# A two-layer transformer block on one Trainium2 core: 28 first expert matmuls ahead instead of 22, 18 of them beside the routing, and fewer subtractions on GpSimd

**Profile.** The page is one execution under the profiler, slowest core; times in us unless marked ns, Lnnn a source line. Parts: engine busy times, 40 slices in busy tenths (PEclk is TensorE's granted clock), DMA queues, the critical chain, the costliest instruction groups (busy, mean ns, idle before and its releaser), DMA issues.

```text
span 2999.8 us, 47347 instructions
## 1 busy us (share of the span) xinstructions
PE 2484.6 (83%) x18966; PEld 2238.8 (75%) x18966; DVE 2057.5 (69%) x3380; ACT 1257.9 (42%) x2061; POOL 792.9 (26%) x420
## 2 busy tenths in 40 slices
PE   1996656779999999986656799999999978767786
PEld 1994346779999999965556789999999858656785
DVE  7867378976666666675587966666666674556974
ACT  1234122554545545533314455454454434435323
POOL 1440035731112112062146611111121250012220
PEclk9998867889999999998878799999999989878898
DMA  7550222236666666643322246566666435222200
GB/s 282 196 211 22 84 75 81 99 115 221 213 211 213 220 214 214 216 167 112 113 70 99 71 173 221 211 217 221 221 215 221 170 126 171 84 102 91 99 1 15
DMA packets 64473, 455.99 MB, mean 152 GB/s; under 512 B 7136, under 2 KB 7264, under 8 KB 10752
## 3 DMA queue, kind: packets, MB, share of 16 engines
q1 hardware_dynamic: 60464, 438.40, 41.3%
q0 software_dynamic: 3792, 14.57, 1.4%
HBM read 451.89 MB, written 1.05 MB: 151 GB/s over the span
## 4 chain that ended last, share of the span: by engine, by line
PE 64%; DVE 22%; issue 6%; ACT 4%; POOL 2%; DMA 1%; PEldq 0%; PEld 0%; POOLq 0%; DVEq 0%; ACTq 0%
PE PS L285 64%; DVE HT L1422 2%; DVE Wt L1325 1%; POOL LO L518 1%; DVE TMP L1348 1%; DVE Wt L1337 1%; DVE Y L2132 1%; DVE h_part L484 1%; POOL Wt L1298 1%; DVE TMP L323 1%; DVE Wt L1220 1%; DVE Wt L1213 1%; DVE Wt L1210 1%; ACT HI L506 1%; DVE SM L868 1%
## 5 line engine op out<-in xcount | busy, mean ns | idle before, releaser
L285 PE MATMUL PS<-h_part,HI 128*128 128x256 f32 x5376 | 1046.8, 296 | 121.0 <-POOL LO L518 69.8
L285 PEld LDWEIGHTS PS<-h_part,HI 128*128 128x128 f32 x5376 | 905.1, 203 | 143.4 <-POOL LO L518 72.1
L285 PE MATMUL PS<-h_part,LO 128*128 128x256 f32 x2688 | 787.0, 293 | 0.0
L285 PEld LDWEIGHTS PS<-h_part,LO 128*128 128x128 f32 x2688 | 545.2, 203 | 0.0
L1356 POOL TENSOR_TENSOR TMP<-TMP,gT 128x512 f16<-128x512 f16 x192 | 228.2, 1188 | 957.6 <-DVE TMP L1348 957.6
L1402 ACT CAST HI<-ring 128x1024 fp32r<-128x1024 f32 x256 | 268.3, 1049 | 209.8 <-PE PS L285 209.8
L285 PE MATMUL PS<-HI,Ch 128*128 128x512 f32 x1024 | 339.0, 412 | 16.8 <-DVE Cl L1426 16.8
L1539 DVE TENSOR_TENSOR LO<-ring,HI 128x1024 fp32r<-128x1024 f32 x212 | 259.5, 1224 | 120.9 <-ACT HI L1402 116.1
L1527 DVE TENSOR_TENSOR LO<-ring,HI 128x1024 fp32r<-128x1024 f32 x212 | 259.6, 1225 | 118.6 <-ACT HI L1078 118.6
L285 PE MATMUL PS<-LO,Ch 128*128 128x512 f32 x1024 | 315.9, 390 | 0.0
L285 PE MATMUL PS<-HI,Cl 128*128 128x512 f32 x1024 | 315.5, 389 | 0.0
(11 more groups left out here) (357 smaller groups left out, 3751.9 us busy)
## 6 DMA issues: line engine op xcount, KB each, us to landing
ring<-w_uv SPq DMA_DIRECT2D x212, 1024.0 KB, 4.9
ring<-w_ada SPq DMA_DIRECT2D x48, 1024.0 KB, 6.0
ring<-w_ad SPq DMA_DIRECT2D x24, 1024.0 KB, 5.1
ring<-w_up SPq DMA_DIRECT2D x22, 1024.0 KB, 4.8
ring<-w_down SPq DMA_DIRECT2D x22, 1024.0 KB, 4.9
ring<-w_abin SPq DMA_DIRECT2D x16, 1024.0 KB, 4.9
ring<-w_wq SPq DMA_DIRECT2D x16, 1024.0 KB, 4.9
ring<-w_min SPq DMA_DIRECT2D x16, 1024.0 KB, 4.8
```

Source lines behind the costliest of these rows:

```text
L285: return pe.matmul(out, lhsT, rhs, start=start, stop=stop)
```

**Old kernel.**

| | us |
|---|---|
| median of 3 runs | 3000.64 (2997.36 to 3002.18) |
| the profiled execution | 3001.16 |
| its span, first to last instruction | 2999.8 |
| PE busy | 2484.6 (83%) |
| DVE busy | 2057.5 (69%) |
| ACT busy | 1257.9 (42%) |
| POOL busy | 792.9 (26%) |
| mean granted clock | 0.919 |

**Reference program.**

```
q = (h @ wq).reshape(n, 8, 2, 128)
s = einsum('nhpd,hpkd->nhpk', q, keys)          # 8 heads, 2 halves, 128 keys each
top_s, top_i = top_k(s, 16)
cand_s = top_s[:, :, 0, :, None] + top_s[:, :, 1, None, :]
best_s, best_pos = top_k(cand_s, 16)            # idx: the 16 best pairs of keys
gate = softmax(best_s)
act = gelu(einsum('nd,nhkd->nhk', h, u_tab[idx]))
out = einsum('nhk,nhkd->nd', gate * act, v_tab[idx])
```

**Patch.**

`LEAD` goes to 28 and a new `LEAD_ROUTE` = 18 says how many of them run beside the routing.

- The 18 get buffers of their own (`lead_hi`, `lead_lo`, two halves each). Head h casts steps 2h and 2h + 1 on ACT after its score copy; the low part of 2h is POOL's, after the DVE has reached head h's second top 16, that of 2h + 1 is DVE's, after that top 16. PE runs `pe_up(2h - 2)` and `pe_up(2h - 1)` behind the scores of head h. Steps 14 to 17 follow after the last head.
- The other ten go with the even groups q of the first gates, and their low parts are DVE's.
- POOL makes no more rows: `FIRST_ROWS` gives 13 groups to ACT and 19 to DVE.
- The low parts of the drain's v move from POOL to DVE, between L1422 and L1426 of the line numbers before.
- wq and up items alternate in the stream. The loop has 100 steps, the drain 28.
- The routing's tiles lie in an arena that is closed before W and the rows are allocated. Gelu results have 30 places instead of 24.

The core of the diff:

```diff
-LEAD = 22
+LEAD = 28
+LEAD_ROUTE = 18
...
-    out, extra = [(f"up{layer}", n) for n in range(LEAD // 2)], list(extra)
+    out, extra = [(f"keys{layer}", 0), (f"wq{layer}", 0)], list(extra)
+    for n in range(LEAD // 2):
+        if n < 7:
+            out.append((f"wq{layer}", n + 1))
+        out.append((f"up{layer}", n))
...
-    FIRST_ROWS = ["act" if q % 4 == 2 else "pool" if q % 8 in (1, 4, 7) else "dve" for q in range(NG)]
+    FIRST_ROWS = ["act" if q % 5 in (1, 3) else "dve" for q in range(NG)]
...
-            if s < 2:
-                act.wait_ge(*group.at(2 * HEADS - 2))
-            elif s < 4:
+            if LEAD_ROUTE <= s < LEAD_ROUTE + 2:
                 act.wait_ge(*group.at(2 * HEADS))
-            elif s < LEAD:
-                act.wait_ge(*up_d.at(s - 3))
-            elif s < LEAD + 2:
-                act.wait_ge(*up_d.at(LEAD))
-            else:
+            elif s >= 2:
                 act.wait_ge(*up_d.at(s - 1))
...
+        def lead_lo(eng, j):
+            h, l = u_at(j)
+            eng.wait_ge(*u_hi.at(j + 1))
+            if j % 2:
+                eng.wait_ge(*u_lo.at(j // 2 + 1))
+            t = eng.tensor_tensor(l, half(up_, j // 2, j % 2), h.bitcast(F), ALU.subtract)
...
+        LEAD_AT = {q: range(LEAD_ROUTE + q // 2, LEAD_ROUTE + q // 2 + int(q % 2 == 0 and LEAD_ROUTE + q // 2 < LEAD + 2))
+                   for q in range(NG)}
...
                 t.then_inc(s_mm.up(), 1)
-            for j in LEAD_AT["after"]:
-                pe_lead(j)
+                if h:
+                    pe_up(2 * h - 2)
+                    pe_up(2 * h - 1)
+            for j in range(2 * HEADS - 2, LEAD_ROUTE - 1):
+                pe_up(j)
...
+                for j in (2 * h, 2 * h + 1):
+                    if h:
+                        act_gelu(j - 2)
+                    act_lead_hi(j)
+            for j in range(2 * HEADS, LEAD_ROUTE):
+                act_gelu(j - 2)
+                act_lead_hi(j)
+            act_gelu(LEAD_ROUTE - 2)
...
+                pool.wait_ge(*second_top[h])
+                lead_lo(pool, 2 * h)
                 if h == HEADS - 1:
+                    for j in range(2 * HEADS, LEAD_ROUTE, 2):
+                        lead_lo(pool, j)
...
-        def dve_gated(s):
+        def dve_gated(s, between=lambda: None):
...
+            between()
             dve.wait_ge(*c_hi.at(s + 1))
...
-                    dve_gated(s)
+                    if s == N0:
+                        dve_last_v(0)
+                        dve_last_v(1)
+                    dve_gated(s, lambda: dve_last_v(s + 2 - N0))
```

More of the change, by code:

```diff
@@ L1004, in peer @@
         CHs = [(ar.get("Ch", 256, dt=R), ar.get("Cl", 256, dt=R)) for _ in range(2)]
-        more = [ar.get("gelu", 256) for _ in range(LEAD - 12)]
+        more = [ar.get("gelu", 256) for _ in range(10)]
         wq, up_, uv, down_, keys = (f"{x}{layer}" for x in ("wq", "up", "uv", "down", "keys"))
-        at = [0]
+        route_ar = Arena()
+        Lh, Ll = route_ar.get("lead_hi", 2048, dt=R), route_ar.get("lead_lo", 2048, dt=R)
         def tp(n):
-            at[0] += n
-            return Wt[:, at[0] - n:at[0]]
+            return route_ar.get("route", n)
         kc_ = tp(2048)
@@ L1025, in peer @@
         order = ([GR[:, 256 * i:256 * i + 256] for i in range(4)] + [LN[:, 256 * i:256 * i + 256] for i in range(8)]
-                 + more + [HT[:, 512 + 256 * i:768 + 256 * i] for i in range(2)])
+                 + more + [HT[:, 512 + 256 * i:768 + 256 * i] for i in range(6)]
+                 + [TMP[:, 1280 + 256 * i:1536 + 256 * i] for i in range(2)])
         NGS = len(order)
@@ L1163, in pe_route @@
                 t.then_inc(sg["best_turned"].up(), 1)
-            for j in LEAD_AT["routed"]:
-                pe_lead(j)
+            pe_up(LEAD_ROUTE - 1)
         def act_route():
@@ L1255, in dve_route @@
                 dve.wait_ge(*d.now())
+                second_top.append(d.now())
                 o = h * 16
@@ L1273, in dve_route @@
             dve.tensor_tensor(e3, b3, b3[:, :, 0:1].to_broadcast([128, 16, 16]), ALU.subtract).then_inc(exps_.up(), 1)
+            for j in range(2 * HEADS + 1, LEAD_ROUTE, 2):
+                lead_lo(dve, j)
             dve.wait_ge(*mx_in.at(1))
@@ L1461, in pe_experts @@
                 pe_gates(q)
-            for j in LEAD_AT["rest"]:
-                pe_lead(j)
             for s in range(128):
@@ L1486, in act_experts @@
                 act_gates(q)
-            for j in LEAD_AT["rest"]:
-                act_lead(j)
             act_u(LEAD, uv, 0, 0)
@@ L1554, in pool_experts @@
             pool.wait_ge(*g_lo.at(1))
-            for q in range(NG):
-                if FIRST_ROWS[q] == "pool":
-                    pool_rows(q)
-                for j in LEAD_AT[q]:
-                    pool_lead(j)
-            for j in LEAD_AT["rest"]:
-                pool_lead(j)
             pool_cols(NG)
@@ L1603, in build @@
     peer(0, mod0[:, 32:40], mod0[:, 24:32], mod0[:, 40:48],
-         [lambda n=n: dve_ada("ada1", n, CR[:, :], mod1) for n in range(24)] + [dve_cond, lambda: None],
-         (99, pool_cond), (103, act_cond))
+         [lambda n=n: dve_ada("ada1", n, CR[:, :], mod1) for n in range(24)] + [dve_cond],
+         (97, pool_cond), (100, act_cond))
     ar = Arena()
```

115 lines of the change are left out of this document (37 added, 78 removed).

**Predicted.** PE bounds the loop; much of DVE's first-gates time is standing behind POOL. Per layer: routing +6, first gates -39.7, loop -33.7, drain +20.1, sum -47.3; -94.6 for both from 3001.16 gives 2906 us, range 2878 to 2946.

**After the run.** Faster: a run takes 3.4% less time than it did.

| | before | with the change |
|---|---|---|
| median of the runs | 3001.03 us (2997.36 to 3002.18, 4 runs) | 2897.39 us (2896.04 to 2898.62, 4 runs) |
| the profiled execution | 3001.16 | 2897.6 |
| span | 2999.8 | 2896.3 |

The ratio is 0.9657, with a 95% interval of 0.964 to 0.9673. The forecast was 2906 us, so it was 8.6 us (0.3%) too high.

What follows compares the result with a forecast made beforehand.

Steps and rivals of the forecast that it cites:

- First gates: Stage before the loop: without POOL beside DVE it falls from 119.7 to 80 us, 39.7 us less a layer.
- Loop: Six of ten steps without gates leave the loop at 5.62 us each: 33.7 us less a layer.
- Drain: Six more steps after the loop at 3.35 us each: 20.1 us more a layer.
- ring: Drain step: product, Ch on ACT, cast, low part on DVE, Cl, next product, none overlapping, 3.35 us.
- rival D: Drain at PE's pace, 2.75 us a step: 17 us a layer less, 2873 us; chance 0.08.
- it would be 10 us more: Upper bound for the drain, were each hand-over between DVE and ACT 0.1 us longer.
- Routing, heads: Routing's heads: added work and blocking offset by less waiting, only the first head pays its low part; +1.5 us a layer.
- Routing, tail: Routing's end: two POOL subtractions delay the last multiplication by 2.1 to 4.3 us; +4.5 us a layer in all.
- Rival A: Routing: PE's short rests keep it at the lower clock, 22.2 us a head, 3028 us; chance 0.06.
- B: First gates: DVE's long durations are its own, not POOL's doing; 2992 us; chance 0.03.
- C: First gates come to 92 us as ACT and DVE wait for leads, heads cost more; 2948 us; chance 0.18.
- A clock near 1.00 in the routing: Sign that the forecast is right: PE's granted clock in the routing, 0.76 before, comes near 1.00.

Runs made afterwards that it cites:

- experiment 2: The changed kernel with the low parts of the drain's v back on POOL: 2899.37 us, ratio 0.9664.
- experiment 3: The changed kernel with DVE making the low part of the drain's next v, cast one step earlier: 2858.96 us, ratio 0.9525.
- experiment 1: The changed kernel with 60 unused POOL subtractions of 128x512 added at the start of each layer's first gates: 2988.1 us (single run).

**Why the prediction came out as it did.**

- **First gates, the term that was mis-sized.** Predicted 80 us, measured 75.7; twice 4.3 is 8.6, nearly the whole error of the forecast, since the other stages' errors (+0.6, -0.4 and -0.5) nearly cancel. The mechanism was right (DVE's rows at 1.22 us, ACT fullest, coupled to DVE). What failed is "69 + 6 + 5 = 80", the 5 us for the end, "last copies, cast and low part before the loop". The measured stage is ACT's busy 69.6 and its waits of 5.9, and nothing stands on top: the end's copies were among the 32 of the sum, its two casts (1.99 us from 600.19) are inside the 69.6, and DVE makes the low part while ACT casts on. The 6 us of waits were right. That ACT's sum came so close (68.8 predicted) is luck: a copy was counted at its 0.36 us, but the next instruction starts 0.25 us after one (539.20 to 539.45), some 3 us too much for 32, while the two casts and a table load of 1.28 us (532.46) were in no term.
- **Loop.** -34.1 against -33.7: six steps at the duration read from the step itself.
- **Drain.** +19.6 against +20.1, with a step of 3.33 against 3.35. That it would stay the same step, with the blocking replaced by a ring, was the least obvious part, and experiment 2 shows it: 3.34 with POOL. But of rival D I wrote that it "needs the casts ahead of Ch, which ACT's program does not have". That condition was wrong. ACT's order did not have to change: it was enough that DVE takes the low part of a cast already made (experiment 3). The bound "it would be 10 us more" for hand-overs 0.1 us longer fits no count of them: each is 2.8 us over 28 steps, so all five of the sum are 14.
- **Routing, heads.** +3.5 us against +1.5: the stretch to the first multiplication is 0.8 us longer (389.40 to 412.25, before 390.20 to 412.29), and the six heads after it 2.7 us (412.25 to 500.33, before 412.29 to 497.63). In the kernel before, DVE waited for scores in five of those six heads, 10.1 us together. Five heads now wait for none and take 14.4 us, beside a mean of 14.22 for the six before: what came in place of the waits, the low part of 1.2 us and pairs that stand behind POOL (1.62 us in most heads, 0.69 unblocked), is a little larger. One head still waited 2.58 us, after PE's rest, and its 15.96 us are 1.5 of the 2.7.
- **Routing, tail.** +3.1 against +4.5: the last multiplication comes 4.1 us later within its head, 2.1 to 4.3 predicted, and what follows it is 1.0 us shorter. From DVE's second top 16 to the last multiplication it took 10.8 us (507.18 to 518.01), 9.0 to 11.2 predicted. Two errors, +2 in the heads and -1.4 in the tail, nearly cancelled; that the routing came out at +6.6 is partly luck.
- **Rival A, the clock.** From 428 us on it did not happen in the heads: 1.00 for 72 us, with PE's longest rest at 1.2 us, where the same stretch before was at 0.79. Ahead of that slow stretches are left, one of them behind the head of 15.96 us, and there is one in the tail, where 3.2 us ran at 0.50 after a rest of 3.1 us. The Trainium skill (TensorE: Matmul & The Clock Gate, section A second HAM failure mode) describes a clock that swings where PE idles briefly between groups of matmuls. The rests of up to 1.2 us in these 72 us do not bear it out; the last section has a rest of 1.4 us that was followed by a slow stretch in one layer and not in the other. "A clock near 1.00 in the routing" was thus right for the middle heads, and 0.92 for the stage.
- **Rivals B and C.** B is refuted by experiment 1. C (gates at 92) did not occur; its mechanism, ACT waiting on PE, is 5.3 us of ACT's waits of 5.9.

**What to carry to other kernels.**

A busy engine in a profile may be standing behind another: compare one instruction's duration with and without its neighbour at work before moving work off it, and take the neighbour away first. When work moves onto an engine that then waits for a second one in every step, look for the one hand-over that could use last step's result; here that reorder on one engine was worth more than the six extra steps ahead, about 38 us against 16. In a sum over a stage, add to the fullest engine's busy time its waits only, since its last instructions are in the busy time already.

**What the runs showed of the hardware.**

- Beside back-to-back 128x512 operations of POOL (60 in 92.49 us, 1.54 each), DVE's 1.22 us became 2.06, its 0.69 us 1.41, its 0.42 us 1.26. Short instructions suffer most in proportion.
- In the routing's tail the clock fell after a rest, not in it. The windows there show PE idle for 3.1 us (506.50 to 509.60), then 1.14 us of matmuls at 1.00, then 3.16 us at 0.50, then 0.98 again. The slow stretch cost PE about 1.6 us (an estimate: half of the 3.16 us) on the path that the last head waits for.
- It is not always so. In the rest of 3.78 us from 415.57 the mean clock is 0.91 already, and the 6.11 us of matmuls behind it ran at 0.50 from the first. After a rest of 1.38 us (406.69 to 408.07) a slow stretch followed as well:

```profile
408.39:411.81 3.42, 3.42 (x18) 3.42 (x17) 3.35 (x10) 0.22 (x1) 0.00 (x0) 0.50 0.25 38
```

In layer 1 the same rest (1448.78 to 1450.16) was followed by matmuls at 1.00. After the rests of up to 1.2 us from 428 to 500 us no slow stretch follows. What decides between these cases is not shown.

- A clock of 1.00 instead of 0.79 in the middle of the routing gave no shorter head, because DVE (68.48 of 72 us) sets it.
